# One engine makes all the low halves of the weights: a split between VectorE and GpSimd is removed

## The chip, the cores and the metric

The kernel runs on the eight cores of one Trainium2 chip, as one program without communication between cores: each core takes 64 of the 512 tokens and computes everything that these need. The time is the device time in microseconds of the slowest core. A core has TensorE (matmuls), VectorE, ScalarE and GpSimd, the queue of SyncE (SP) that issues most loads, and 16 DMA engines. In the profile they are PE, DVE, ACT, POOL and SP; PEld is TensorE loading its weights.

## The reference, cut to what matters

One decoder layer in float32 on 512 tokens of 2048 channels: projections to queries, keys, values and to the two halves of a gated unit; causal differential attention over 8 heads; a causal depthwise convolution of 31 taps; an output projection and a layer norm; then retrieval of experts (a query projection, two score tables, the best 16 of 256 candidates, 4 such lists per token half, one row of `peer_u` and one of `peer_v` gathered for each), and a last layer norm.

```
proj = x @ w_in                      # queries | keys | values | gated unit
p = softmax(q1 k1 + bias) - lam * softmax(q2 k2 + bias);  attn = rms(p @ v)
conv = silu(LN(depthwise31(a * sigmoid(gate))))
x = LN(alpha * x + concat(attn, conv) @ w_out)
x = LN(alpha * x + sum over experts of gate * gelu(x . u[e]) * v[e])
```

## The kernel before, in words

All products with a weight matrix are made in a split form. A float32 weight is cut into a high half (`hi`, a rounded copy that ScalarE makes, line 550) and a low half (`raw_low`, raw minus `hi`, a subtraction, `make_low`, line 387, whose instruction is on line 388). TensorE multiplies high by high, high by low and low by high and adds all in one PSUM bank (`PRODUCTS`, line 80).

The weights come as 144 units of 2 x 128 rows and 512 columns, so 1024 elements in each of 128 partitions. Their order is the string `LOADS` (line 65): K for keys, G for the gated unit, Q for queries, V for values, O, A and B for parts of the output projection, W for the experts' query projection. A unit's name here is its letter and number: V3 is the fourth value unit. SP loads two units at a time into one of a ring of slots, as the matmuls of earlier units free them (line 419); `hi` has six slots, so ScalarE, and with it the low halves, can be up to six units ahead of TensorE (line 549).

Each engine walks the units in this one order, in its own written-out program. TensorE waits for the low half of a unit (`wait_low`, line 363), does its matmuls and then whatever is hung on that unit in its own `after` table: the logits of head h and the transposes of head h-2 after V(h-2), lines 972 to 974, for instance. ScalarE makes the high half of a unit and then its tasks. VectorE makes its part of the low half of a unit, if it has one, and then the tasks hung on it (lines 1419 to 1424):

```
for u in range(FIRST_LATE):
    window_parts(u, tail_low, rest_low)
    if takes_part(u, False):
        low(u)
    for task in after[u]:
        task()
```

The tasks that matter here: `conv_taps` (line 1109, 62 operations in all, hung on query and key units, lines 1382 to 1385), `query_blocks`, `softmax_start` (line 1174: a bias addition on line 1182, which waits for the logits and for the transposes of head h-2, and a maximum on line 1184), `normalise` (line 1186), `join_maps` (line 1193), hung on V0 to V7 (lines 1395 to 1405); `head_norm`, `attn_low`, `keep_part`; `add_mix` and `first_norm` in the output projection; and `route_head` (line 1302), which finds a list's experts and so gives the numbers for the gathers. Waiting tasks hold up what stands behind them on their engine.

GpSimd makes the remaining part of the low half of each unit in its own loop (lines 511 to 524), between them it masks a head's bias (`mask_bias`), and does two operations of the first norm. At W10 it issues the first gathers, and after the loop all others (lines 526 to 536), 64 rows of `peer_u` and 64 of `peer_v`, each 1 MB.

`low_columns` (line 123) says which columns of a unit go to whom. Before the change: of K0, K1, all G, O10 to O15, A, B, W6 and W7 VectorE makes 352 columns of 512 in each row and GpSimd 160; of Q VectorE makes 192 and GpSimd 320; all other K, all V, O0 to O9, W0 to W4 and W8 to W11 are GpSimd's alone; W5 and the units from `FIRST_LATE` (W12) on are VectorE's alone. So 123 units have a part for GpSimd.

Of the kernel before, what the change touches and what calls it, by code (L numbers as in the profile page):

```python
# [30 lines left out]
CB = 512  # L31
# [42 lines left out]
def unit(u):  # L74

    return LOADS[u // 2], 2 * LOADS[:u // 2].count(LOADS[u // 2]) + u % 2
# [1 line left out]

U_WQ = at("W", 0)
PRODUCTS = ((0, 0), (0, 1), (1, 0))  # L80
LOW_Q = 192
LOW_DVE = 352

GLU_BANKS = (0, 1, 2, 0)
GLU_T_BANKS = (4, 1)
# [22 lines left out]
FIRST_LATE = U_WQ + 12  # L108
# [13 lines left out]

def low_columns(u, pool):

    kind, n = unit(u)
    if kind == "K" and n >= 2 or kind == "V" or kind == "O" and n < 10 or kind == "W" and (n < 5 or 8 <= n < 12):
        split = 0
    elif kind == "Q":
        split = LOW_Q
    elif kind == "W" and n == 5 or u >= FIRST_LATE:  # L130
        split = CB
    else:
        split = LOW_DVE
    return slice(split, CB) if pool else slice(0, split)


def takes_part(u, pool):
    cols = low_columns(u, pool)
    return cols.stop > cols.start
# [44 lines left out]
def layer(nc, xT, x_own, pad_row, valid, w_in, b_glu, chan_par, lq1, lk1, lq2, lk2, subln_g, rel_bias_t, w_out,  # L184
# [124 lines left out]
    with ctx:  # L309
# [142 lines left out]
        def _(pool):  # L452
# [14 lines left out]
            def low(u):  # L467
                pool.wait_ge(unit_hi, u + 1)
                make_low(nc.gpsimd, u, low_columns(u, True)).then_inc(lo_pool, 1)
# [568 lines left out]
        def _(dve):  # L1038
            def low(u):
                dve.wait_ge(unit_hi, u + 1)  # L1040
                make_low(nc.vector, u, low_columns(u, False)).then_inc(lo_dve, 1)
# [454 lines left out]
```

## Time and profile before

| | |
|---|---|
| median of the runs (lowest, highest) | 834.89 us (832.76, 835.05) |
| profiled execution, span of the slowest core | 836.6 us (cores from 825.7 up); no other time of it is given |
| TensorE matmuls busy | 627.2 us (75%) |
| VectorE busy | 484.8 us (58%) |
| ScalarE busy | 225.3 us (27%) |
| GpSimd busy | 419.4 us (50%) |
| DMA | 221.96 MB, 265 GB/s on average |

Busy time says how long an engine had an instruction in work, not what it held up: TensorE waits through a stage that another engine or the loads bound, and an engine that is busy half the time can still be the last to finish where somebody waits. So the profile is read by stages: 0 to 126 us the first key units and the gated unit, to 232.5 the queries and the other keys with the convolution, to 342.4 the values with the softmax, to 376 the output projection, to 419 the first norm and the first list of experts, and then the gathers.

### The profile page before, as it was taken

The numbers are of one execution on the slowest core, as the hardware profiler recorded it, in microseconds if no ns is written. First come the engines' busy times: TensorE is split into PE (matmuls) and PEld (weight loads), VectorE is DVE, ScalarE is ACT, GpSimd is POOL, SyncE is SP. The second block draws the span as 40 slices with busy tenths as digits, with TensorE's granted clock in tenths as the row PEclk, the third lists the DMA queues.
The fourth block names the chain that finished last, engine by engine and source line by source line (L and its number), as shares of the span: only waits on it lengthen the run. The fifth ranks groups of instructions, "written<-read, shape, count | busy, mean of one in ns | idle before, by whom it ended". The sixth has DMA issues, their size and how long they took to land.

```text
span 836.6 us, 6175 instructions; the slowest of 8 cores (825.7 to 836.6 us)
## 1 busy us (share of the span) xinstructions
PE 627.2 (75%) x2134; PEld 356.6 (43%) x2134; DVE 484.8 (58%) x662; ACT 225.3 (27%) x330; POOL 419.4 (50%) x275
## 2 busy tenths in 40 slices
PE   7626999659899999987667986665677666657665
PEld 6415776447577888765444321111122111112112
DVE  3316777979965403586799667456443434434444
ACT  3214666213355433572473011001000000000001
POOL 4215887999456866495764343424232232232301
PEclk9857999969999999997889999999988999998998
DMA  8666878614532787997579999999999999999991
GB/s 250 134 189 207 291 251 261 216 50 151 179 118 82 241 283 251 312 301 249 198 257 327 316 326 350 340 337 329 347 336 346 328 344 340 334 323 348 344 367 57
DMA packets 64062, 221.96 MB, mean 265 GB/s; under 512 B 4538, under 2 KB 8826, under 8 KB 47106
## 3 DMA queue, kind: packets, MB, share of 16 engines
q0 software_dynamic: 18432, 134.23, 47.0%
q1 hardware_dynamic: 42768, 81.27, 30.2%
q10 hardware_dynamic: 2832, 6.08, 2.7%
q8 instruction: 17, 0.28, 0.1%
q14 instruction: 13, 0.11, 0.0%
HBM read 221.01 MB, written 0.54 MB: 265 GB/s over the span
## 4 chain that ended last, share of the span: by engine, by line
DMA 42%; PE 26%; DVE 13%; POOL 9%; issue 5%; SPq 2%; ACT 2%; ACTq 0%
DMA raw_late<-peer_u,idx 21%; DMA raw<-peer_u,idx 11%; PE psum L838 10%; POOL raw_low L388 7%; DMA raw<-peer_v,idx 6%; DMA raw<-w_in 5%; PE psum L791 4%; PE psum L813 3%; PE psum L804 3%; DVE raw_low L388 2%; PE psum L1020 2%; DVE conv_pr L1122 2%; DVE conv_y L1132 2%; SPq L428 2%; DVE junk L1357 1%
## 5 line engine op out<-in xcount | busy, mean ns | idle before, releaser
L388 POOL TENSOR_TENSOR raw_low<-raw,hi 128x320 fp32r<-128x320 f32 (+2 forms) x104 | 226.5, 2203 | 101.8 <-ACT hi L550 101.6
L1357 DVE SCALAR_TENSOR_TENSOR junk<-raw_late,x 128x2048 f32<-128x2048 f32 x48 | 110.0, 2291 | 126.2 <-DMA raw_late<-peer_u,idx 126.2
L1020 PE MATMUL psum<-raw,spread 128*64 128x512 f32 x264 | 136.5, 667 | 56.0 <-DMA raw<-peer_v,idx 45.4
L1020 PE MATMUL psum<-raw_late,spread 128*64 128x512 f32 x248 | 119.8, 629 | 52.6 <-DMA raw_late<-peer_v,idx 46.7
L550 ACT ACTIVATE hi<-raw 128x1024 fp32r<-128x1024 f32 x112 | 114.5, 1056 | 126.9 <-PE psum L791 46.1
L491 POOL DMA_INDIRECT raw_late<-peer_u,idx x48 | 49.5, 1030 | 171.6 <-DVE junk L1357 156.2
L388 DVE TENSOR_TENSOR raw_low<-raw,hi 128x704 fp32r<-128x704 f32 (+2 forms) x72 | 96.7, 1370 | 58.8 <-ACT hi L550 58.4
L763 ACT ACTIVATE gelu<-dots 128x1 f32<-128x1 f32 x64 | 12.6, 203 | 339.1 <-DVE junk L1357 339.0
L1020 PEld LDWEIGHTS psum<-raw,spread 128*64 128x64 f32 x264 | 37.7, 152 | 153.7 <-issue 97.5
L791 PE MATMUL psum<-actT,hi 128*128 128x512 f32 x256 | 83.4, 408 | 26.0 <-POOL raw_low L388 25.9
L1020 PEld LDWEIGHTS psum<-raw_late,spread 128*64 128x64 f32 x248 | 33.8, 145 | 137.2 <-issue 93.5
L838 PE MATMUL psum<-hi,actT 128*128 128x512 f32 x256 | 80.1, 394 | 1.7 <-ACT kT L565 1.7
L791 PEld LDWEIGHTS psum<-actT,hi 128*128 128x128 f32 x256 | 50.1, 198 | 38.9 <-POOL raw_low L388 23.8
L813 PE MATMUL psum<-hi,mixT 128*128 128x512 f32 x96 | 42.6, 444 | 24.7 <-POOL raw_low L388 19.6
L1357 DVE SCALAR_TENSOR_TENSOR junk<-raw,x 128x2048 f32<-128x2048 f32 x16 | 36.6, 2290 | 35.1 <-DMA raw<-peer_u,idx 35.1
L838 PEld LDWEIGHTS psum<-hi,actT 128*128 128x128 f32 x256 | 47.5, 188 | 12.2 <-ACT kT L565 2.1
L791 PE MATMUL psum<-actT,raw_low 128*128 128x512 f32 x128 | 51.6, 403 | 0.0
L804 PE MATMUL psum<-hi,actT 128*94 128x512 f32 x128 | 40.9, 401 | 11.0 <-POOL raw_low L388 11.0
L491 POOL DMA_INDIRECT raw<-peer_u,idx x16 | 16.2, 1011 | 58.1 <-DVE junk L1357 57.3
L838 PE MATMUL psum<-raw_low,actT 128*128 128x512 f32 x112 | 43.7, 390 | 0.0
L813 PE MATMUL psum<-hi,x1T 128*128 128x512 f32 x64 | 32.0, 500 | 14.5 <-DVE raw_late_low L388 8.9
L491 POOL DMA_INDIRECT raw<-peer_v,idx x33 | 37.3, 1132 | 8.9 <-issue 8.6
(186 smaller groups left out, 810.7 us busy)
## 6 DMA issues: line engine op xcount, KB each, us to landing
raw<-w_in SPq DMA_DIRECT2D x38, 1024.0 KB, 7.5
raw<-w_out SPq DMA_DIRECT2D x11, 1024.0 KB, 6.9
raw_late<-peer_wq SPq DMA_DIRECT2D x10, 1024.0 KB, 13.5
raw<-peer_wq SPq DMA_DIRECT2D x6, 1024.0 KB, 16.5
raw_late<-w_out SPq DMA_DIRECT2D x5, 1024.0 KB, 8.8
x_rest<-xT SPq DMA_DIRECT2D x3, 768.0 KB, 14.2
bias_t<-bias_rows ACTq DMA_DIRECT2D x16, 128.0 KB, 3.1
raw<-w_in SPq DMA_DIRECT2D x2, 512.0 KB, 8.6
```

The source lines that it names most:

```text
L388: return engine.tensor_tensor(unit_low(u)[:, :, cols], unit_raw(u)[:, :, cols], hi[:, u % HI_SLOTS, :, cols].bitcast(F32), ALU.subtract)
L428: sp.dma_start(dst[:, k0:k1, :], xT[k0 * P:k1 * P, cols].rearrange("(j p) t -> p j t", p=P)).then_inc(arrived[i], 16)
L491: nc.gpsimd.indirect_dma_start(row_buffer(slots[s]), None, table[0], bass.IndirectOffsetOnAxis(idx[:, j:j + 1], 0)).then_inc(arrived[s], 16)
L550: nc.scalar.activation(hi[:, u % HI_SLOTS, :, :], unit_raw(u), ACT.Copy).then_inc(unit_hi, 1)
L791: last = nc.tensor.matmul(psum[:, K_BANKS[b][c], :], w[wi][:, kk, c * P:(c + 1) * P], actT[:, kt, ai, :], start=(kt == 0 and n == 0), stop ...
L804: last = nc.tensor.matmul(psum[0:CONV_T, GLU_BANKS[b], :], actT[:, kt, ai, T - CONV_T:T], w[wi][:, kk, :], start=(kt == 0 and n == 0), sto ...
L813: last = nc.tensor.matmul(psum[:, bank, :], lhs(kt0 + kk), w[wi][:, kk, :], start=(first and kk == 0 and wi == 0), stop=(end and kk == UK ...
L838: last = nc.tensor.matmul(psum[:, V_BANKS[b][c], :], actT[:, kt, ai, c * P:(c + 1) * P], w[wi][:, kk, :], start=(kt == 0 and n == 0), stop ...
L1020: last = nc.tensor.matmul(psum[0:OWN, ACC[c], :], spread[:, j % SPREADS, :], row_buffer(v_slots[j % len(v_slots)])[:, c * CB:(c + 1) * CB] ...
L1122: conv(nc.vector.tensor_tensor(products(tap), conv_in[:, :, tap:tap + OWN], of_channel(tap), ALU.mult))
L1132: conv(nc.vector.tensor_tensor(conv_y[:, :, :], products(tap), conv_y[:, :, :] if tap else of_channel(TAPS), ALU.add))
L1357: nc.vector.scalar_tensor_tensor(junk[:, j % 2, :], row_buffer(u_slots[s]), 1.0, x1[:, :], ALU.mult, ALU.mult, accum_out=dots[:, j:j + 1]) ...
```

## The change

`low_columns` no longer looks at the kind of unit: the split lies behind the last column, so that VectorE's slice is always all 512 columns (1024 elements per partition with the two rows) and GpSimd's is always empty. `takes_part` is then false for GpSimd at every unit, and TensorE's `wait_low` waits for VectorE alone. Nothing else in the order of any engine is touched.

```diff
-LOW_Q = 192
-LOW_DVE = 352
@@ def low_columns(u, pool)
-    kind, n = unit(u)
-    if kind == "K" and n >= 2 or kind == "V" or kind == "O" and n < 10 or kind == "W" and (n < 5 or 8 <= n < 12):
-        split = 0
-    elif kind == "Q":
-        split = LOW_Q
-    elif kind == "W" and n == 5 or u >= FIRST_LATE:
-        split = CB
-    else:
-        split = LOW_DVE
+    split = CB
     return slice(split, CB) if pool else slice(0, split)
```

## Rows read from the trace of the kernel before

**Rows 1.** Head of the page: span and number of instructions.
```profile
span 836.6 us, 6175 instructions; the slowest of 8 cores (825.7 to 836.6 us)
```

**Rows 2.** Windows by stage: busy us of each engine, granted clock, DMA share.
```profile
core 5: us, PE busy (x) PEld busy (x) DVE busy (x) ACT busy (x) POOL busy (x), PEclk, DMA share, GB/s
...
126.00:232.50 106.50, 79.66 (x328) 60.57 (x326) 93.25 (x88) 38.49 (x44) 88.17 (x31) 0.90 0.52 175
232.50:342.40 109.90, 109.86 (x508) 88.94 (x509) 44.74 (x58) 47.55 (x74) 73.34 (x35) 1.00 0.62 205
...
419.00:836.60 417.60, 288.39 (x656) 93.83 (x656) 225.31 (x354) 45.17 (x101) 138.32 (x128) 0.92 0.94 320
```

**Rows 3.** Subtractions by shape (busy, mean ns), and GpSimd's durations min/median/max.
```profile
L388 POOL TENSOR_TENSOR raw_low<-raw,hi 128x1024 fp32r<-128x1024 f32 x40 | 103.6, 2611 | 34.4 <-ACT hi L550 34.4
L388 DVE TENSOR_TENSOR raw_late_low<-raw_late,hi 128x1024 fp32r<-128x1024 f32 x13 | 15.5, 1220 | 0.0
L388 POOL TENSOR_TENSOR raw_low<-raw,hi x104: 858/1885/25059, 11.0 to 413.4; 128x320 fp32r<-128x320 f32 x48, 128x1024 fp32r<-128x1024 f32 x40, 128x640 fp32r<-128x640 f32 x16
```

**Rows 4.** Timeline of VectorE (start, us): two taps; two subtractions and what follows.
```profile
169.60 0.67 DVE L1122 TENSOR_TENSOR conv_pr<-conv_in,chan 128x512 f32<-128x512 f32 x1
170.21 0.67 DVE L1132 TENSOR_TENSOR conv_y<-conv_pr,conv_y 128x512 f32<-128x512 f32 x1
...
443.15 2.35 DVE L388 TENSOR_TENSOR raw_low<-raw,hi 128x1024 fp32r<-128x1024 f32 x2
445.42 2.28 DVE L1357 SCALAR_TENSOR_TENSOR junk<-raw_late,x 128x2048 f32<-128x2048 f32 x1
```

**Rows 5.** TensorE's waits for GpSimd: us in all, times, longest.
```profile
PE psum L813 <- POOL raw_low L388: 25.2, 5, 17.7
```

**Rows 6.** Chain of waits (start, us): two key units, two O units, logits.
```profile
94.40 10.88 PE psum L791 x48
...
265.35 0.86 PE psum L896 x2
...
273.42 1.85 PE psum L813 x8
```

**Rows 7.** Timeline of TensorE: first query matmul, end of V0, first matmul of V4.
```profile
138.16 0.39 PE L813 MATMUL psum<-hi,mixT 128*128 128x512 f32 x1
...
237.44 0.60 PE L883 MATMUL psum<-ident,qs 128*128 128x128 f32 x4
...
259.62 0.70 PE L838 MATMUL psum<-hi,actT 128*128 128x512 f32 x2
```

**Rows 8.** Timelines of ScalarE (key copies) and VectorE (softmax of two value units).
```profile
231.91 2.04 ACT L565 ACTIVATE kT<-psum 128x512 f32<-128x512 f32 x4
...
240.65 0.69 DVE L1182 TENSOR_TENSOR ex<-psum,bias_t 128x512 f32<-128x512 f32 x1
...
242.63 0.68 DVE L1197 TENSOR_REDUCE pT<-psum 128x256 f32<-128x512 f32 x1
...
260.00 0.69 DVE L1182 TENSOR_TENSOR ex<-psum,bias_t 128x512 f32<-128x512 f32 x1 [2.95 <-PE psum L906]
```

**Rows 9.** Timeline of VectorE from the output projection to the first list of experts.
```profile
361.14 0.42 DVE L1213 TENSOR_TENSOR mixT<-psum,mixT 128x256 fp32r<-128x256 f32 x1 [0.72 <-ACT mixT L641]
...
376.64 0.68 DVE L1231 TENSOR_TENSOR x<-psum,low_half 64x512 f32<-64x512 f32 x1 [2.44 <-ACT low_half L657]
...
380.02 2.91 DVE L1246 SCALAR_TENSOR_TENSOR x<-x,ln_mv,gb 64x512 f32<-64x512 f32 x1
...
384.52 4.05 DVE L1246 SCALAR_TENSOR_TENSOR x<-x,ln_mv,gb 64x512 f32<-64x512 f32 x1
...
389.61 0.73 DVE L1246 SCALAR_TENSOR_TENSOR x<-x,ln_mv,gb 64x512 f32<-64x512 f32 x1
...
412.39 3.46 DVE L1317 TENSOR_SCALAR pick_u<-best_c 128x16 uint32<-128x16 uint32 x1
```

**Rows 10.** Windows of the W units, with bursts of 16 matmuls after waits.
```profile
419.00:426.00 7.00, 5.51 (x16) 3.96 (x16) 6.93 (x10) 7.00 (x9) 5.24 (x3) 0.69 0.51 176
426.00:433.00 7.00, 4.74 (x16) 2.69 (x16) 7.00 (x9) 6.12 (x7) 4.34 (x4) 1.00 0.94 301
```

## The prediction

> **What bounds the kernel now.** The profiled execution spans 836.6 us on its slowest core [rows 1]. No other time of that execution is shown, so sums are made against the span; the median of the runs, 834.89, lies 1.7 below it, and I take 1.7 off at the end. I read the windows by stage first [rows 2]. From 419.0 on the DMA engines are busy 94% of the time: 128 gathers of expert rows, the same before and after. That stage ends as much earlier or later as the expert numbers are known, so the question is how far that moment moves. From 126.0 to 232.5 (the query units and half of the key units) TensorE is busy 79.7 of 106.5 us, VectorE 93.3 and GpSimd 88.2. From 232.5 to 342.4 (the value units) TensorE is busy 109.86 of 109.9: nothing else counts there, and VectorE works only 44.7 us.
>
> Then the forms of the subtraction [rows 3]: 1024 columns take GpSimd 2611 ns and VectorE 1220 ns, and one GpSimd subtraction lasted 25,059 ns. That one lies in the run of convolution taps: VectorE's tap operations follow each other there at 0.61 us (170.21 - 169.60, first and last of a pair that repeats from 152 to 172) [rows 4] and GpSimd got nothing done. TensorE's waits on GpSimd in this second stage are the 25.2 us of L813, 17.7 of them in one piece [rows 5]. So GpSimd is late there, and taking the work from it must gain something. What it costs is read from VectorE's program order.
>
> **The change, part by part.** GpSimd drops 123 subtractions and keeps its mask additions, the two norm operations and the gathers. TensorE then waits on one semaphore per unit instead of two. VectorE issues one subtraction of all 1024 columns for each of the 144 units; two in a row start 1.135 us apart ((445.42 - 443.15)/2, with GpSimd doing no arithmetic) [rows 4], and TensorE can start about 0.05 after one ends, so 1.22 where it waits. ScalarE's order, the loads on SP and what they wait for don't change; they follow TensorE. On GpSimd's queue the masks and the first gather have nothing ahead of them any more.
>
> Stage A, up to the first query matmul at 138.16 [rows 7]: the loads set the pace until 67; then the first low of a key unit is done on VectorE instead of GpSimd, about 1.2 us sooner, and TensorE runs without a pause after that. -1.2.
>
> Stage B, first query matmul to the end of the first value unit (V0). VectorE's order is: low of a unit, then the tasks hung on that unit. From 136.96 (138.16 - 1.2) it is never idle until the low of K14 is done: 21 lows at 1.135 = 23.8; 62 tap operations at 0.605 = 37.5 (no longer interleaved with GpSimd's); glu_value and query_blocks, four passes of 512 columns at about 0.7 (estimate from the tap rows) = 2.8. Together 64.1, so the low of K14 (the last of the 21) is done at about 201.2. TensorE needs less (a key unit of 24 matmuls 5.44, a query unit of four 0.92 [rows 6]), so VectorE is the bound. Then the two go in turns: K14 5.44 and logits 0.86 [rows 6] to 207.5; softmax_start of head 0 (two passes, 1.45) and the low of K15, 1.2, queued behind it, to 210.1; K15 to 215.6; ScalarE's four key copies 2.04 [rows 8], then mean, centring, softmax_start, normalise, square sum and the low of V0, together 5.1 (each pass 0.6 to 0.7), to 222.7; V0 to 228.1. Before, V0 ended at 237.44 [rows 7]. Gain 9.3, stage A's 1.2 within it.
>
> Stage C, the value units. Here GpSimd made the lows ahead of time, hidden under 5.44 us of matmuls each. Now the low of V(u+1) stands on VectorE behind softmax_start of head u+2, which waits for the logits and the transposes that TensorE does after V(u); and TensorE's next unit waits for that low. Before, TensorE began V4 at 259.62 and VectorE the bias addition at 260.00 [rows 7, 8], 0.38 later, in parallel. Now in series: 0.38, then 1.98 from the bias addition to join_maps (242.63 - 240.65 [rows 8]), 0.61 for join_maps, 1.17 for the low, 0.05: 4.2 us of TensorE idling. V0 to V1: 4.1 (query_blocks 1.4 in front, but it starts sooner). V1 to V2, V2 to V3, V3 to V4: 4.2 each (conv_scale fits in V1's place because TensorE's extra sum also falls there). V4 to V5: 4.8 with conv_low. V5 to O0: 4.2. That is 25.7. After it lows come at 1.135 where the two O units take 0.92: 0.5. V7 to O2: transposes, join_maps, low, two more lows: 2.5. V11 to O6, behind head_norm which waits for the values: 0.5. All other lows of this stage run up to six units ahead. Total +29.2.
>
> Stage D, to the expert numbers. I count on the clock of before, with the shift of stages B and C set aside. VectorE is the bound from attn_low(1) on, which ends at 361.5 (0.42 from 361.14 [rows 9]) since TensorE's work ahead of it is the same: ten lows 11.4 and three add_mix of 1.32 put the last add_mix at 376.8, against 376.64 [rows 9]: no change, though TensorE is done with its B units some 4 us earlier. Then the first norm: the column passes beside GpSimd's lows took 2.91 and 4.05 [rows 9]; alone such a pass takes 0.73 [rows 9]. With their second passes that is 7 us less; I give 1.5 back because GpSimd's own two norm operations stay. The lows of W3 to W7, now behind the norm on VectorE, are made at TensorE's pace: about -5.7 at the end of W7. Before route_head come four lows that GpSimd made, 4.5, less 0.7 beside TensorE's scores: -1.9. In route_head one operation on 16 columns lasted 3.46 [rows 9], under GpSimd's lows; 3.3 go. -5.2 at the expert numbers.
>
> The clock. TensorE's granted clock was 1.00 (2.4 GHz) through the value units before [rows 2]; the bursts that follow idle times now are new there. Nearest rows: two windows of the W units, where TensorE also waits about 2 us for VectorE before each burst of 16 [rows 10]: 1.00 in one, 0.69 in the other (half of the time at 1.2 GHz), where 31% of 5.5 us busy, 1.7, was lost. So a burst loses 0 to 1.7; with pauses of 4 us instead of 2 I take 1.0. Ten bursts count (K14, K15, V0, V1 to V5, O0 to V6, O2 to V8): +10, between 0 and 17. The Trainium skill (TensorE: Matmul & The Clock Gate, HAM oscillation) describes a loop whose waits drop the clock again before every burst; by it the term would be 17, by the window at 1.00 it would be 0.
>
> Sum: -9.3 + 29.2 - 5.2 + 10 = +24.7; 836.6 + 24.7 - 1.7 = 859.6, say 860.
>
> **The rivals.**
> 1. Faster, 820. The value stage costs nothing, because VectorE has the room: 44.7 busy of 109.9 us, and 26 more lows of 1.135 make 74. Then only the gains stay: 836.6 - 9.3 - 5.2 - 1.7 = 820.4. For it: the busy share, GpSimd's 2611 against 1220 ns, the 17.7 us wait. Against it: the order of issue. It decides at the point where the low of V1 is made before TensorE has finished V0's transposes; by program order it can't be. The Trainium skill (GPSIMD Engine Reference, Engine selection) says that elementwise work on a tile belongs on VectorE, GpSimd being about twice as slow with two inputs. The row agrees on the ratio (2.1); by that rule the time is this rival's 820.
> 2. No change, 834 to 836. Only the low itself is exposed, because the softmax passes still fall beside TensorE's logits: seven times 1.25 plus 3.5 makes C 12.3, and with 0 to 3 for the clock 836.6 - 9.3 + 12.3 - 5.2 - 1.7 = 832.7 to 835.7. Against it: the bias addition also waits for the transposes, TensorE's last work before the next unit.
> 3. Much slower, 886. The pauses keep the clock at 1.2 GHz through all of stage C: six value units lose 5.44 each instead of 1, +26. For it: 0.69 after pauses of only 2 us. Against: 5.4 us of dense work in each burst.
> That GpSimd keeps a part can't be: the split is now at the last column for every unit, so its share is empty.
>
> **How the numbers follow.** Forecast 0.80, rival 1 0.07, rival 2 0.05, rival 3 0.05, something else slower 0.03. The forecast without any clock loss is 849.6, with the full one 866.6; stage D may gain 8 or nothing (5 either way) and stage B be off by 4: 844 to 876. About 0.3% can be told from no change. Faster: rival 1 and part of rival 2, 0.09; the same 0.05; slower 0.86.
>
> **What would show it.** TensorE idle some 4.2 us before each of V1 to V5 and before O0, put down to VectorE L388; VectorE's taps at 0.6 throughout; V0 ending near 228 (later by the clock's loss); the single 3.46 and 4.05 passes gone; the gather stage as long as before. I am wrong if TensorE's matmuls of V1 to V5 follow each other without that pause, or if the gather stage itself changes length.

## The result, and the profile after

The changed kernel takes 874.09 us (median; 871.79 to 875.19) against 834.97 us of the kernel before beside it: 1.0461 times, 95% interval 1.0436 to 1.0486. It is slower by 39 us. The forecast was slower, 860, in 844 to 876: sign, place and range held, but the point is 14 us short, and the main cause is one term of the sum, the clock.

The head of the page of the kernel after, to be set against [rows 1]:

```profile
span 872.3 us, 6038 instructions; the slowest of 8 cores (859.6 to 872.3 us)
```

Windows of the kernel after (columns as in [rows 2]): the query and key units, the value stage from the end of V0 to the end of V15, the gathers, and then one line each for the bursts (runs of matmuls that follow a wait) of K14, K15, V0, V2 and O0 with O1.

```profile
126.00:228.30 102.30, 80.70 (x321) 60.21 (x320) 78.87 (x103) 42.40 (x51) 32.45 (x3) 0.93 0.57 185
236.40:386.50 150.10, 123.64 (x488) 96.60 (x487) 59.53 (x77) 44.15 (x66) 5.11 (x4) 0.85 0.47 148
457.00:872.30 415.30, 295.31 (x656) 97.43 (x656) 225.89 (x356) 45.36 (x101) 137.38 (x128) 0.90 0.95 325
202.40:210.20 7.80, 7.79 (x25) 6.29 (x26) 0.90 (x1) 0.00 (x0) 0.00 (x0) 0.72 0.13 51
213.60:221.00 7.40, 7.36 (x27) 5.99 (x28) 0.00 (x0) 1.11 (x2) 1.28 (x1) 0.77 0.13 37
227.90:236.40 8.50, 8.46 (x25) 6.64 (x26) 0.00 (x0) 0.00 (x0) 1.28 (x1) 0.64 0.01 4
256.03:264.10 8.07, 8.07 (x25) 6.44 (x26) 0.00 (x0) 0.00 (x0) 1.28 (x1) 0.67 0.05 12
310.64:314.21 3.57, 3.57 (x8) 2.80 (x9) 3.53 (x5) 1.06 (x1) 0.00 (x0) 0.50 0.96 218
```

The same value stage before, by the same two ends, is this line of the kernel before:

```profile
237.40:342.20 104.80, 104.80 (x487) 84.77 (x486) 41.51 (x54) 45.11 (x69) 69.90 (x34) 1.00 0.65 214
```

These two lines hold most of the result. Before, TensorE was busy for all of the 104.80 us at a granted clock of 1.00. After, the stage lasts 150.10: TensorE is idle for 150.10 - 123.64 = 26.5 us, and it is busy 123.64 - 104.80 = 18.8 us longer with the same matmuls, because its clock is 0.85 on average. So 45.3 us are lost here, in two parts: waiting, and a lower clock after each wait.

The whole ledger, with the length of each stage in us:

| stage | before | after | difference |
|---|---|---|---|
| A and B: start to the end of V0 | 237.4 | 236.4 | -1.0 |
| C: to the end of V15 | 104.8 | 150.1 | +45.3 |
| D: to the numbers of the first list of experts | 76.3 | 70.5 | -5.8 |
| gathers, to the end | 418.1 | 415.3 | -2.8 |
| span | 836.6 | 872.3 | +35.7 |

TensorE's timeline in the kernel after (first matmul or pair of a burst, in brackets the idle time before it and what ended it), with two pairs from inside V2's burst:

```profile
202.41 1.22 PE L781 MATMUL psum<-actT,hi 128*128 128x512 f32 x2 [5.47 <-DVE raw_low L378]
213.64 1.22 PE L781 MATMUL psum<-actT,hi 128*128 128x512 f32 x2 [2.64 <-DVE raw_low L378]
227.94 1.22 PE L828 MATMUL psum<-hi,actT 128*128 128x512 f32 x2 [5.95 <-DVE raw_low L378]
256.03 1.22 PE L828 MATMUL psum<-hi,actT 128*128 128x512 f32 x2 [3.98 <-DVE raw_low L378]
257.48 1.05 PE L828 MATMUL psum<-hi,actT 128*128 128x512 f32 x2
261.32 0.62 PE L828 MATMUL psum<-hi,actT 128*128 128x512 f32 x2
269.49 1.22 PE L828 MATMUL psum<-hi,actT 128*128 128x512 f32 x2 [3.99 <-DVE raw_low L378]
```

The pauses before V1 to V5 and O0 are 4.01, 3.98, 3.99, 3.99, 4.59 and 3.99, 24.55 in all, each put down to VectorE's low half. Inside a burst the two levels of the clock (1.2 and 2.4 GHz) can be read directly: a pair of matmuls takes 1.05 us at 257.48 and 0.62 at 261.32. More than half of the burst is run at the lower level.

VectorE's timeline in the kernel after: a value unit's tasks, the two norm passes that were slow before, and the operation on 16 columns in `route_head`.

```profile
265.64 0.69 DVE L1172 TENSOR_TENSOR ex<-psum,bias_t 128x512 f32<-128x512 f32 x1 [9.66 <-PE psum L896]
267.62 0.68 DVE L1187 TENSOR_REDUCE pT<-psum 128x256 f32<-128x512 f32 x1
268.22 1.22 DVE L378 TENSOR_TENSOR raw_low<-raw,hi 128x1024 fp32r<-128x1024 f32 x1
423.14 0.74 DVE L1236 SCALAR_TENSOR_TENSOR x<-x,ln_mv,gb 64x512 f32<-64x512 f32 x1
424.58 1.74 DVE L1236 SCALAR_TENSOR_TENSOR x<-x,ln_mv,gb 64x512 f32<-64x512 f32 x1
454.16 0.17 DVE L1307 TENSOR_SCALAR pick_u<-best_c 128x16 uint32<-128x16 uint32 x1
```

The first three lines are the loop that the change closed. VectorE waits 9.66 us for TensorE's transposes (L896), works 3.8 us, and the last thing it makes, the low half that ends at 269.44, lets TensorE start at 269.49. Neither engine is working while the other is. The others answer [rows 9]: 2.91 and 4.05 us became 0.74 and 1.74, and 3.46 became 0.17.

The group of VectorE's subtractions (against [rows 3]), one pair of masks in GpSimd's timeline, and TensorE's waits for VectorE (against [rows 5]) in the kernel after:

```profile
L378 DVE TENSOR_TENSOR raw_low<-raw,hi 128x1024 fp32r<-128x1024 f32 x112 | 133.0, 1225 | 54.3 <-ACT hi L540 53.8
155.27 31.17 POOL L465 TENSOR_TENSOR bias_t<-bias_t,pad_s 128x512 f32<-128x512 f32 x2 [152.21 <-DMA bias_t<-bias_rows]
PE psum L828 <- DVE raw_low L378: 26.5, 6, 5.9
```

A low half costs 1225 ns on average, as reckoned. The last line's 26.5 us are the six waits before V0 to V5; that they equal stage C's idle time is chance, since V0's wait lies ahead of that stage and those of O0 and O2 (another line of code) within it.

### The profile page after: what moved, and what is told of

Read it like the earlier page. It is cut to its first block, busy times and chain, and to the rows that moved or that the text cites. A ratio compares the mean times of both kernels' runs of the same rounds, so it can differ in the third digit from the quotient of the medians.

```text
span 872.3 us, 6038 instructions; the slowest of 8 cores (859.6 to 872.3 us)
## 1 busy us (share of the span) xinstructions
PE 653.4 (75%) x2134; PEld 370.9 (43%) x2134; DVE 482.7 (55%) x711; ACT 225.8 (26%) x330; POOL 183.8 (21%) x152
## 4 chain that ended last, share of the span: by engine, by line
DMA 38%; PE 31%; DVE 21%; issue 5%; SPq 2%; ACT 1%; POOL 0%; DVEq 0%; ACTq 0%
DMA raw<-peer_u,idx 22%; PE psum L828 12%; DMA raw_late<-peer_u,idx 7%; PE psum L781 6%; DVE raw_low L378 6%; DMA raw<-w_in 5%; PE psum L803 5%; PE psum L794 4%; DMA raw<-peer_v,idx 3%; DVE junk L1347 2%; DVE raw_late_low L378 2%; DVE conv_pr L1112 2%; SPq L418 2%; DVE conv_y L1122 2%; PE psum L1010 1%
## 5 line engine op out<-in xcount | busy, mean ns | idle before, releaser
L378 DVE TENSOR_TENSOR raw_low<-raw,hi 128x1024 fp32r<-128x1024 f32 x112 | 133.0, 1225 | 54.3 <-ACT hi L540 53.8
L828 PE MATMUL psum<-hi,actT 128*128 128x512 f32 x256 | 92.6, 447 | 26.5 <-DVE raw_low L378 26.5
L781 PE MATMUL psum<-actT,hi 128*128 128x512 f32 x256 | 85.4, 417 | 35.2 <-DVE raw_low L378 34.4
L465 POOL TENSOR_TENSOR bias_t<-bias_t,pad_s 128x512 f32<-128x512 f32 x8 | 38.8, 4860 | 243.5 <-DMA bias_t<-bias_rows 243.5
L828 PEld LDWEIGHTS psum<-hi,actT 128*128 128x128 f32 x256 | 55.9, 222 | 41.7 <-DVE raw_low L378 28.9
L828 PE MATMUL psum<-raw_low,actT 128*128 128x512 f32 x112 | 49.5, 442 | 0.0
L472 POOL TENSOR_TENSOR x<-x,gb 64x512 f32<-64x512 f32 x2 | 3.2, 1587 | 169.5 <-ACT x L654 169.5
L481 POOL DMA_INDIRECT raw_late<-peer_v,idx x31 | 35.3, 1137 | 13.3 <-issue 7.5
## 6 DMA issues: line engine op xcount, KB each, us to landing
x_rest<-xT SPq DMA_DIRECT2D x3, 768.0 KB, 13.4
```

The costliest lines, as they stand in the source:

```text
L378: return engine.tensor_tensor(unit_low(u)[:, :, cols], unit_raw(u)[:, :, cols], hi[:, u % HI_SLOTS, :, cols].bitcast(F32), ALU.subtract)
L465: nc.gpsimd.tensor_tensor(b, b, pad_s[:, :], ALU.add).then_inc(bias_ok, 1)
L481: nc.gpsimd.indirect_dma_start(row_buffer(slots[s]), None, table[0], bass.IndirectOffsetOnAxis(idx[:, j:j + 1], 0)).then_inc(arrived[s], 16)
L781: last = nc.tensor.matmul(psum[:, K_BANKS[b][c], :], w[wi][:, kk, c * P:(c + 1) * P], actT[:, kt, ai, :], start=(kt == 0 and n == 0), stop ...
L828: last = nc.tensor.matmul(psum[:, V_BANKS[b][c], :], actT[:, kt, ai, c * P:(c + 1) * P], w[wi][:, kk, :], start=(kt == 0 and n == 0), stop ...
```

## The experiments

Theory: the loss is the order on VectorE. The low half of the next value unit stands behind softmax tasks that wait for TensorE's last work of this unit; each pause then costs a second time through the clock. Rival: the loss is the amount of work put on VectorE, or its competition with GpSimd, and order matters little. Stage C runs from the end of V0 to the end of V15.

**1. GpSimd gets back the value units and O0 to O9 only.**

```diff
-    split = CB
+    kind, n = unit(u)
+    split = 0 if kind == "V" or kind == "O" and n < 10 else CB
```

> The low halves of the value units and of O0 to O9 go back to GpSimd, all others stay on VectorE. Theory (the whole loss lies in the value stage, by VectorE's order and the clock that drops with the pauses): stage C returns to its 105 us and the gains of the other stages stay, 7 to 9 at the end of V0, 6 up to the expert numbers, 3 after them: 817 to 822, faster than before. Rival (VectorE is simply given too much work, wherever it is): the query stage and the output projection lose too, 835 to 860.

Measured 828.58 us, 0.9902 times the time before (0.9864 to 0.9941): the rest of the change is a gain, and stage C is back at 104.8 us, as its window shows:

```profile
232.28:337.08 104.80, 104.80 (x488) 84.74 (x486) 41.17 (x52) 44.48 (x67) 62.37 (x28) 1.00 0.65 213
```

The time lies some 7 us above the expected range. Where part of that went, from the timelines of GpSimd, VectorE and TensorE in this kernel:

```profile
196.55 9.95 POOL L379 TENSOR_TENSOR raw_low<-raw,hi 128x1024 fp32r<-128x1024 f32 x2 [9.05 <-ACT hi L541]
200.27 0.68 DVE L1113 TENSOR_TENSOR conv_pr<-conv_in,chan 128x512 f32<-128x512 f32 x1
200.87 3.43 DVE L1123 TENSOR_TENSOR conv_y<-conv_pr,conv_y 128x512 f32<-128x512 f32 x2
204.22 3.35 DVE L379 TENSOR_TENSOR raw_low<-raw,hi 128x1024 fp32r<-128x1024 f32 x1
207.63 1.22 PE L782 MATMUL psum<-actT,hi 128*128 128x512 f32 x2 [9.64 <-DVE raw_low L379]
```

GpSimd makes the lows of V0 and V1 early, just as VectorE ends its taps. Two VectorE operations of 0.6 take 3.43 together, the low of K14 3.35 instead of 1.22, and TensorE waits 9.64 before K14 where the kernel after waits 5.47. These 4.2 us are why V0 ends at 232.3, only 5.1 earlier than before, where 7 to 9 were expected. The larger part of the rest lies in the gathers: 419.0 us, where some 3 less than the 418.1 before were expected. The Trainium skill (SBUF — State Buffer, section "SBUF: two separate sides") says that VectorE and GpSimd contend for a shared port pair, and that the loser is blocked for the whole instruction rather than slowed in proportion. The rows agree in kind: until 200.87 the taps keep their 0.6 spacing while GpSimd's pair of lows is open for 4.3 us, and then VectorE is the one that stands.

**2. The kernel before, with only those units moved to VectorE.**

```diff
-    if kind == "K" and n >= 2 or kind == "V" or kind == "O" and n < 10 or kind == "W" and (n < 5 or 8 <= n < 12):
+    if kind == "K" and n >= 2 or kind == "W" and (n < 5 or 8 <= n < 12):
@@
-    elif kind == "W" and n == 5 or u >= FIRST_LATE:
+    elif kind == "V" or kind == "O" and n < 10 or kind == "W" and n == 5 or u >= FIRST_LATE:
```

> The kernel before, with only the low halves of the value units and of O0 to O9 moved to VectorE. Theory: stage C loses its 45 us in full and nothing is gained elsewhere, 875 to 882, slower than the whole change. Rival (the loss needs the load of the other stages on VectorE): 835 to 850.

Measured 887.16 us, 1.0607 times (1.0575 to 1.064), above the expected range. The window of its value stage:

```profile
241.40:391.20 149.80, 123.33 (x487) 96.30 (x486) 59.94 (x77) 44.14 (x66) 11.52 (x9) 0.85 0.48 146
```

It is the kernel after's line almost to the digit (149.80 against 150.10, 123.33 against 123.64), so stage C's loss comes whole from these units and from nothing else in the change. The excess over the expectation lies ahead of it: V0 ends at 241.4, 4.0 later than before, where TensorE now also waits 6.73 us for V0's own low half, which went behind tasks on VectorE.

**3. The kernel after, with the pauses filled.** TensorE does 15 passes of the kernel's own `keep_clock` (small products of a tile of ones, read by nobody) after the work hung on V0 to V5.

```diff
+            for n in range(6):
+                then("V", n, keep_clock, 15, 6 if n else CONV_BANK)
             then("V", 10, values, 0)
```

> The changed kernel, with 15 small matmuls on TensorE (into banks that nobody reads) after each of V0 to V5, which fill some 3.5 of the 4.0 us of each pause; the low halves are made no sooner. Theory (the pauses let the clock fall): V1 to V5 and O0 to V6 run at 2.4 GHz again, some 2.65 us less for each, 858 to 862, with the waits for VectorE still there. Rival 1 (the clock falls for another reason): no change, 872 to 876. Rival 2 (the matmuls run past the pause): slower, 876 to 885.

Measured 860.98 us, 1.0305 times (1.0263 to 1.0346), 13.1 below the kernel after. A filler in TensorE's timeline, one burst and the whole value stage in the windows of this kernel:

```profile
248.32 3.51 PE L922 MATMUL psum<-ones 128*128 128x128 f32 x30
263.50:269.00 5.50, 5.50 (x24) 4.55 (x25) 0.00 (x0) 5.44 (x11) 1.30 (x1) 1.00 0.03 8
235.40:371.30 135.90, 129.53 (x667) 105.98 (x666) 59.54 (x77) 44.17 (x66) 5.17 (x4) 0.99 0.50 163
```

The low halves come at the same point of each unit, yet the stage is 135.9 instead of 150.1. So 14.2 us come back, most of the 18.8 us of slower matmuls; what is left over 104.8, 31 us, is the waiting itself (now with small products in it) and the slower matmuls of O2 to V8, which have no filler ahead. This separates the two parts by measurement.

**4. The kernel after, with the next unit's low half made ahead of the tasks, K15 to O0.** VectorE's amount of work is the same to the instruction.

```diff
             for u in range(FIRST_LATE):
                 window_parts(u, tail_low, rest_low)
-                if takes_part(u, False):
+                if not ahead(u):
                     low(u)
+                if ahead(u + 1):
+                    low(u + 1)
                 for task in after[u]:
                     task()
```

(`ahead(u)` is `at("K", 14) < u <= at("O", 0)`.)

> The changed kernel, with VectorE making the low half of the next unit before the tasks hung on the present one, for K15 to O0; the same work on the same engine. Theory (place in the order, not load): the 4 us pauses before V1 to O0 and those before K15 and V0 go, and the clock stays at 2.4 GHz there: 818 to 828, faster than before. Rival (VectorE can't carry 26 more subtractions beside the softmax): pauses of 1 us or more stay, 840 to 860.

Measured 826.7 us, 0.9888 times (0.9857 to 0.9919): 47 us below the kernel after. VectorE's timeline in this kernel, a value unit, and the window of stage C:

```profile
234.32 1.22 DVE L378 TENSOR_TENSOR raw_low<-raw,hi 128x1024 fp32r<-128x1024 f32 x1
238.49 0.69 DVE L1172 TENSOR_TENSOR ex<-psum,bias_t 128x512 f32<-128x512 f32 x1 [2.95 <-PE psum L896]
240.48 0.68 DVE L1187 TENSOR_REDUCE pT<-psum 128x256 f32<-128x512 f32 x1
241.08 1.21 DVE L378 TENSOR_TENSOR raw_low<-raw,hi 128x1024 fp32r<-128x1024 f32 x1
222.70:335.40 112.70, 107.73 (x487) 85.47 (x486) 59.03 (x77) 44.15 (x67) 6.35 (x5) 0.98 0.61 199
```

The same four steps as after, but the low half is one unit further on, so VectorE's wait for the transposes (2.95 instead of 9.66) lies beside TensorE's next unit. The rival falls here: all 144 low halves are still on VectorE. Stage C is 112.7. What it has over 104.8 is two waits, before O1 (3.06) and O2 (1.92), and 107.73 - 104.80 = 2.9 of slower matmuls; one unit ahead is not enough there because an O unit takes only 0.92 [rows 6].

**5. The kernel before, with only the pauses.** TensorE waits for `join_maps` of head h before it goes on after V(h). The low halves stay with GpSimd.

```diff
+            def pause(h):
+                pe.wait_ge(pT_ok, h + 1)
+
+            for h in range(6):
+                then("V", h, pause, h)
             then("V", 10, values, 0)
```

> The kernel before, with all low halves where they were, in which TensorE, after its transposes behind each of V0 to V5, also waits until VectorE's join_maps of that head is done, before it goes on to the next unit. Theory (a pause of TensorE is enough to let the clock fall, whoever causes it): six pauses of 2.7 to 3.5 us, 18 to 20 in all, and matmul bursts of about 8 us instead of 5.5 behind them, 12 to 15 more: 864 to 872. Rival (the clock fell through what VectorE and GpSimd do, not through the pause): the pauses alone, 853 to 856, with bursts of 5.5 us.

Measured 868.1 us, 1.0386 times (1.0367 to 1.0405). Three beginnings of value units in TensorE's timeline (V2, V4, V5), and the windows of stage C, of V2's burst and of V4's, in this kernel (it has other line numbers: L1202 is in `join_maps`):

```profile
254.94 1.22 PE L838 MATMUL psum<-hi,actT 128*128 128x512 f32 x2 [2.85 <-DVE pT L1202]
279.10 0.73 PE L838 MATMUL psum<-hi,actT 128*128 128x512 f32 x2 [2.85 <-DVE pT L1202]
293.38 1.22 PE L838 MATMUL psum<-hi,actT 128*128 128x512 f32 x2 [7.25 <-DVE pT L1202]
235.60:376.10 140.50, 116.68 (x487) 92.56 (x486) 38.27 (x54) 44.72 (x67) 68.71 (x34) 0.89 0.50 159
255.00:263.00 8.00, 8.00 (x23) 6.37 (x24) 0.00 (x0) 0.94 (x1) 3.61 (x2) 0.63 0.23 70
279.10:284.80 5.70, 5.70 (x25) 4.74 (x26) 0.00 (x0) 1.00 (x1) 3.34 (x2) 1.00 0.23 68
```

With no subtraction moved, stage C grows by 35.7 us: 140.50 - 116.68 = 23.8 of idle time and 116.68 - 104.80 = 11.9 of slower matmuls. So the serial order alone makes a loss of this kind, four fifths of its size, with both parts in it. Before V5 the pause is 7.25, because `conv_low` and `normalise` stand ahead of `join_maps` and take 2.65 and 2.37 us there (0.68 and 0.55 in the kernel after), beside GpSimd's subtractions. The last two lines show that a burst's loss is not fixed by its pause: after the same 2.85 us V2 ran at 0.63 and V4 at 1.00.

**6. The kernel after, with three low halves ahead from K14 to O9.**

```diff
+            done = -1
             for u in range(FIRST_LATE):
                 window_parts(u, tail_low, rest_low)
-                if takes_part(u, False):
-                    low(u)
+                more = 3 if at("K", 14) <= u <= at("O", 9) else 0
+                while done < u + more:
+                    done += 1
+                    low(done)
                 for task in after[u]:
                     task()
```

> The changed kernel, with VectorE three low halves ahead of the tasks from K14 to O9. Theory (place in the order): the pauses that one unit of lead leaves, 3.1 us before O1 and 1.9 before O2, go too, and those behind head_norm: 817 to 823. Rival (the lead itself now delays the softmax, which TensorE needs at once): 826 to 835.

Measured 818.19 us, 0.9784 times (0.9768 to 0.98), faster than both kernels. Its value stage:

```profile
222.80:327.60 104.80, 104.80 (x487) 84.77 (x486) 57.87 (x75) 43.64 (x67) 6.42 (x5) 1.00 0.66 211
```

104.80 of 104.80 busy at 1.00, as before the change, with VectorE's subtractions hidden in it (57.87 us busy against 41.51). And V0 ends at 222.8, against 236.4 in the kernel after: that is the pauses before K15 and V0 (2.64 + 5.95) and the slower matmuls behind them (7.4 x 0.23 + 8.5 x 0.36 = 4.8), 13.4 of 13.6. The pause before K14 is still there, 5.47.

**7. The same, with `route_head` of the first list hung on W7 instead of W11.**

```diff
-            then("W", 11, route_head, 0)
+            then("W", 7, route_head, 0)
```

> As the one with three low halves ahead, and VectorE finds the first list's experts right after the first scores (hung on W7), before the low halves of W8 to W11. Theory (the gather stage starts as much earlier as the expert numbers are known): some 3.5 to 4.5 less than without that, 813 to 819. Rival (W8 to W11 then come 9 us later, and free their slots for the gathers later): no gain, or up to 4 slower.

Measured 820.0 us, 0.9844 times (0.978 to 0.9909): no gain over experiment 6, so the theory of a gain falls and the rival stands. GpSimd's gathers and TensorE's first W unit after the scores, first in the kernel of experiment 6 and then in this one:

```profile
392.25 1.12 POOL L481 DMA_INDIRECT raw_late<-peer_u,idx  x1 [23.67 <-DVE idx L1290]
399.12 1.75 POOL L481 DMA_INDIRECT raw_late<-peer_u,idx  x1 [4.55 <-DVE idx L1329]
386.42 0.50 PE L803 MATMUL psum<-hi,x1T 128*128 128x512 f32 x1 [0.47 <-DVE raw_late_low L378]
```

```profile
387.24 1.12 POOL L481 DMA_INDIRECT raw_late<-peer_u,idx  x1 [20.03 <-DVE idx L1290]
399.66 0.94 POOL L481 DMA_INDIRECT raw_late<-peer_u,idx  x1 [10.10 <-PE psum L803]
395.10 0.79 PE L803 MATMUL psum<-hi,x1T 128*128 128x512 f32 x1 [10.49 <-DVE raw_late_low L378]
```

The list is known 5.0 us earlier (393.66 instead of 398.68), and the first gather goes out 5.0 earlier. But the third gather starts at 399.66 against 399.12: it now waits 10.10 us for a slot that TensorE frees with its W units, and these wait 10.49 (0.47 in experiment 6) for low halves that stand behind `route_head` on VectorE. The gather stage grew from 417.7 to 423.2, and that ate the 5.0.

## Why the prediction came out as it did

- **The reading of the bound, and the order on VectorE.** Held. Experiments 2, 4 and 5 show it from three sides: the value units alone, the same work in another order, and the same order without the work.
- **The bound in the second stage.** The 25.2 us of L813 [rows 5] are not all in that stage, as the prediction says: the 17.7 are, the other 7.5 lie at O, B and W units (5.33 of them at 413.55). The sum does not use the 25.2.
- **Stage A and B, -9.3 before the clock.** Held to about 1 us. The first query matmul came at 137.05 (136.96 forecast), and VectorE was busy for 63.92 of the 64.00 us from 138 to 202. The low of K14 was due at 201.2 (the sum gives 201.1) and TensorE began K14 at 202.41; V0 was due at 228.1 and ended at 236.4, of which 7.0 is the clock (7.8 x 0.28 + 7.4 x 0.23 + 8.5 x 0.36, from the three windows), so 229.4 without it.
- **Stage C, +29.2 without the clock.** 26.5 us of idle time. The six pauses were 24.55 against 25.7; the waits at the O units were shorter, 1.92 before O2 against 2.5.
- **Stage D, -5.2.** -5.8. Counted from the end of V15, the last add_mix came at 34.42 (34.44 before), as forecast unchanged, and the gain lies in the norm and behind it.
- **Gathers, 0.** -2.8 in this execution. The stage lasted 415.1 to 419.0 in the profiled executions of before, after and experiments 1 to 6, so I don't count this as an effect, nor as the sign of being wrong that the prediction names.
- **The clock, +10. This is the step that failed**, in its size: 7.0 for K14, K15 and V0 and 18.8 in stage C, 25.8 in all, 2.6 for each of the ten bursts where I took 1.0 and bounded it by 1.7. Its excess of 15.8 is more than the whole miss of the span, 35.7 - 24.7 = 11.0; the shorter pauses (2.7), the gathers (2.8) and stage D (0.6) took some back, and stage B gave 1.3 less. The upper bound was no bound: the term ran 8.8 past it. That the time still lies within 844 to 876 is therefore partly luck: the smaller terms took back 4.8 of the excess, and without them it would have been 879. I took the bound of 1.7 from a W window with 5.51 us of matmuls after waits of about 2 us [rows 10], and used a value between its two ends although these pauses are twice as long. (A mean of 0.69 is 62% of the time at 1.2 GHz, not half as written there; the 1.7 does not use that.) The pairs at 257.48 and 261.32 show why that was too little: the lower level lasts well into the burst, so a burst of a whole value unit can lose more than the 16 matmuls of that window did. The Trainium skill (TensorE: Matmul & The Clock Gate, section "HAM oscillation") describes bursts that each start at the lower clock again after a wait. The trace of the kernel after agrees for nine of the ten bursts, whose granted clocks lie between 0.50 (O0 and O1) and 0.77 (K15); the one from O2 on, after the shortest pause (1.92), begins at the upper level (0.40 us for a matmul at 329.27) and falls just behind it (0.63 at 329.86). The term by that reading, 17, was nearer to the 25.8 than mine.
- **Span to median, -1.7.** After, the median lies 1.8 above the profiled span; that is the other 3.5 us of the 14.
- **The rivals.** Rival 1 (820, the value stage is free because VectorE has room) fell for this change. Experiment 6 measures 818.19 and a value stage that costs nothing: the room was there, and the order kept it from being used. That the two numbers are so close is partly chance, since V0 ends 14.6 earlier than before there, not 9.3. Rival 3's 886 was wrong in that the clock did rise within each burst. Under rival 1 the Trainium skill (GPSIMD Engine Reference, Engine selection) was cited: elementwise work on a tile belongs on VectorE. The runs agree on the price of one operation (2611 against 1225 ns); the 820 by that rule was not reached in this order (874.09), and was with the low halves three ahead (818.19).

## What to carry to other kernels

Before work is moved to a faster engine, ask not how busy that engine is but what stands ahead of the moved work in its order, and whether any of that waits for the engine that will consume it; if so the two engines take turns, and the cure is to issue the moved work some units ahead of the tasks that wait. A pause of TensorE has a second price, the slower matmuls behind it: here about 0.7 of the pause once more (18.8 to 26.5; 0.5 in experiment 5, 11.9 to 23.8), to be bounded by the longest burst that could run wholly at the lower level, not by one window elsewhere. And an input that was known earlier gained nothing in experiment 7, because the buffers it needs are freed by work that the move itself delayed.

## What the runs showed of the hardware that was not expected

GpSimd's two masks took 31.17 us while VectorE ran taps and subtractions without a gap (1.28 for one in V2's burst, while VectorE was idle): it hardly got on beside them, and nothing was lost only because nobody waited for the masks. In experiment 1 it went the other way as well, and VectorE's low half took 3.35 us instead of 1.22. And small matmuls on a tile of ones for 3.51 us were enough to keep the granted clock at 1.00 through a unit of real work behind them, where idle pauses of 4.0 to 4.6 us left it at 0.65 to 0.68 (V1 to V5 in the kernel after). Why one burst of experiment 5 ran at 0.63 and another at 1.00 after equal pauses stays open.
